# Row-wise refill of the first four expert rooms and column halves for the last four weight transfers

**Profiler page.** The page is one execution under the profiler, slowest core; times in us unless marked ns, Lnnn a source line. Parts: engine busy times, 40 slices in busy tenths (PEclk is TensorE's granted clock), DMA queues, the critical chain, the costliest instruction groups (busy, mean ns, idle before and its releaser), DMA issues.

```text
span 1194.5 us, 16626 instructions
## 1 busy us (share of the span) xinstructions
PE 1098.5 (92%) x6691; PEld 785.0 (66%) x6691; DVE 507.0 (42%) x999; ACT 419.2 (35%) x800; POOL 16.4 (1%) x28
## 2 busy tenths in 40 slices
PE   7999999999999999999999996998978797879786
PEld 6988988888999999798678885332323232323231
DVE  4778774795666555676875323010101000100011
ACT  4667666844666444664345312000100000000000
POOL 3000000000000000000000000000000000000000
PEclk9999999999999999999999997999999999999998
DMA  8735334343465667254241985799999999999995
GB/s 230 247 116 190 116 130 145 128 157 135 148 211 157 176 163 208 83 199 141 72 141 72 361 333 221 295 427 427 428 427 427 429 427 428 427 428 430 424 422 235
DMA packets 95108, 309.45 MB, mean 259 GB/s; under 512 B 6016, under 2 KB 41096, under 8 KB 83080
## 3 DMA queue, kind: packets, MB, share of 16 engines
q1 hardware_dynamic: 94296, 307.42, 66.8%
q0 software_dynamic: 496, 1.07, 0.4%
q10 hardware_dynamic: 256, 0.10, 0.0%
HBM read 307.53 MB, written 1.05 MB: 258 GB/s over the span
## 4 chain that ended last, share of the span: by engine, by line
PE 72%; DMA 23%; DVE 3%; ACT 1%; issue 1%; SPq 1%; ACTq 0%; DVEq 0%
PE bank L438 71%; DMA parts_room<-in_w_up 7%; DMA arena<-in_w_down 4%; DMA parts_room<-in_w_down 3%; DMA arena<-in_w_up 3%; DMA ring<-in_w_down 3%; DMA xh<-in_w_down 2%; SPq L1137 1%; PE bank L671 0%; DMA arena<-in_x 0%; DVE parts L1689 0%; DVE roots_room L1661 0%; DVE hidden_parts L1901 0%; DVE arena L2218 0%; ACT parts L1262 0%
## 5 line engine op out<-in xcount | busy, mean ns | idle before, releaser
L438 PE MATMUL bank<-parts 128*128 128x256 f32 (+1 forms) x2352 | 299.8, 288 | 1.4 <-issue 1.2
L438 PEld LDWEIGHTS bank<-parts 128*128 128x128 f32 x2352 | 288.3, 191 | 15.2 <-issue 12.0
L1262 ACT ACTIVATE parts<-ring 128x512 fp32r<-128x512 f32 x328 | 203.7, 629 | 227.1 <-PE bank L438 218.2
L1689 DVE TENSOR_TENSOR parts<-ring,parts 128x512 fp32r<-128x512 f32 x328 | 218.9, 689 | 120.5 <-ACT parts L1262 118.7
L438 PE MATMUL bank<-hidden_parts,parts 128*128 128x256 f32 x1024 | 164.9, 283 | 0.0
L438 PE MATMUL bank<-arena 128*32 128x512 f32 (+4 forms) x548 | 149.7, 487 | 11.3 <-DMA arena<-in_w_down 2.7
L438 PE MATMUL bank<-arena,roots_room 128*32 128x512 f32 x400 | 131.6, 607 | 15.4 <-DMA ring<-in_w_gate 5.5
L438 PEld LDWEIGHTS bank<-hidden_parts,parts 128*128 128x128 f32 x1024 | 141.4, 192 | 0.1
L2205 DVE TENSOR_TENSOR sqr<-bank,arena 128x512 f32<-128x512 f32 x8 | 5.2, 686 | 273.5 <-ACT arena L1579 273.5
L438 PEld LDWEIGHTS bank<-arena 128*128 128x128 f32 (+2 forms) x548 | 78.8, 194 | 54.1 <-issue 40.8
L438 PE MATMUL bank<-ring,roots_room 128*32 128x512 f32 x224 | 98.2, 600 | 7.8 <-DMA xh<-in_w_up 4.0
(11 more groups left out here) (300 smaller groups left out, 955.3 us busy)
## 6 DMA issues: line engine op xcount, KB each, us to landing
ring<-in_w_in SPq DMA_DIRECT2D x21, 2048.0 KB, 8.0
arena<-in_w_gate SPq DMA_DIRECT2D x14, 2048.0 KB, 34.6
arena<-in_w_down SPq DMA_DIRECT2D x13, 2048.0 KB, 37.1
arena<-in_w_up SPq DMA_DIRECT2D x11, 2048.0 KB, 36.8
ring<-in_w_ff_in SPq DMA_DIRECT2D x8, 2048.0 KB, 7.8
ring<-in_w_ff_out SPq DMA_DIRECT2D x8, 2048.0 KB, 9.0
parts_room<-in_w_up SPq DMA_DIRECT2D x8, 2048.0 KB, 36.8
ring<-in_w_gate SPq DMA_DIRECT2D x7, 2048.0 KB, 35.3
```

The costliest lines, as they stand in the source:

```text
L438: return nc.tensor.matmul(o, lhsT=l, rhs=r, start=first, stop=last)
L1262: A(w_part[0][:, p % PIECES], piece_of(n, p), ACT.Copy).then_inc(S("pieces rounded"), 1)
L1689: X.tensor_tensor(w_part[1][:, p % PIECES], piece_of(n, p), w_part[0][:, p % PIECES].bitcast(F32), ALU.subtract).then_inc(S("pieces split" ...
```

**Starting point.**

| what | value |
|---|---|
| time, median of 3 runs | 1196.36 us (1196.31 to 1196.43) |
| time of the profiled execution | 1196.45 us |
| its span | 1194.5 us |
| TensorE busy | 1098.5 us (92%) |
| VectorE busy / ScalarE busy | 507.0 us / 419.2 us |
| chain that ended last: TensorE / DMA | 72% / 23% |
| read from HBM | 307.53 MB |
| data rate in the 40 slices of the page, slices 26 to 39 | 295, then 422 to 430 GB/s |
| 2 MB transfers of the first layer's input weights (runs of 2 KB), issue to landing, median | 8.0 us |

**Reference program.**

```python
def expert_choice_ffn(u, w_router, w_gate, w_up, w_down):
    b, l, d = u.shape
    cap = CAPACITY_FACTOR * l // N_EXPERTS
    logits = jnp.einsum('bld,de->ble', u, w_router).astype(jnp.float32)
    aff = jax.nn.softmax(logits, axis=-1)
    g, idx = lax.top_k(aff.transpose(0, 2, 1), cap)
    xin = jax.vmap(lambda ub, ib: ub[ib])(u, idx)
    hg = jnp.einsum('becd,edf->becf', xin, w_gate)
    hu = jnp.einsum('becd,edf->becf', xin, w_up)
    eo = jnp.einsum('becf,efd->becd', jax.nn.silu(hg) * hu, w_down)
    weighted = eo * g[..., None].astype(eo.dtype)
    return jax.vmap(lambda ib, wb: jnp.zeros((l, d), wb.dtype).at[ib.reshape(-1)].add(wb.reshape(-1, d)))(idx, weighted)
```

**Change tried.** The first block of the first group is computed row by row over all four experts, and signals after each row. The rooms of the first four units are refilled by sixteen transfers of 512 KB, one for each row and unit, four after each signal. The last four transfers of 2 MB become eight of 1 MB: first the lower 512 columns of the four rows, then the upper ones, in runs of 2 KB. The lower half of the output is summed, copied, spread and stored before the products of the upper half are made; ScalarE takes its half after a signal of its own in every group.

```diff
@@ -344,6 +344,12 @@
         last_loaded = {L2 + 12 + i: S(f"last unit {i} loaded") for i in range(2)}
         moe_loaded = [S(f"expert ring slot {s} loaded") for s in range(MOE_RING)]
 
+        by_rows = range(MOE_RING, MOE_RING + GROUP)
+
+        def last_piece(i):
+            room = moe_room[(LAST_ROWS + i // 2) % MOE_RING]
+            return room[:, UNIT // 2 * (i % 2):UNIT // 2 * (i % 2 + 1)].rearrange("p (e c) -> p e c", c=512)
+
         def moe_slot(n):
             return moe_room[n % MOE_RING].rearrange("p (e j c) -> p e j c", j=RUN, c=D)
 
@@ -987,27 +993,51 @@
 
                 def unit_ready(u):
                     n = first_unit + u
+                    if n in by_rows:
+                        pe.wait_ge(S("rows refilled"), 16 * len(by_rows) * (RUN - 1))
                     pe.wait_ge(moe_loaded[n % MOE_RING], 16 * (n // MOE_RING + 1))
 
 
                 pe.wait_ge(emptied[6], g + ug[6])
                 for b in range(4):
                     pe.wait_ge(emptied[b], g * 2 + ug[b])
-                def block(u, pair, banks, src, q):
+                def product(u, pair, banks, src, q, h, j):
+
+                    k = RUN * q + j
+                    for e in pair:
+                        w = moe_slot(first_unit + u + e)[:, 0, j, 512 * h:512 * h + 512]
+                        last = mm(bank[banks + h][CAP * e:CAP * e + CAP, :], src[:, k, CAP * e:CAP * e + CAP], w,
+                                  k == 0, k == KD - 1)
+                    return last
+
+                def block(u, pair, banks, src, q, lower=""):
 
                     for i in pair:
                         unit_ready(u + i)
                     for h in range(2):
                         for j in range(RUN):
-                            k = RUN * q + j
-                            for e in pair:
-                                w = moe_slot(first_unit + u + e)[:, 0, j, 512 * h:512 * h + 512]
-                                last = mm(bank[banks + h][CAP * e:CAP * e + CAP, :], src[:, k, CAP * e:CAP * e + CAP], w,
-                                          k == 0, k == KD - 1)
+                            last = product(u, pair, banks, src, q, h, j)
+                        if h == 0 and lower:
+                            last.then_inc(S(lower), 1)
                     last.then_inc(S("expert block"), 1)
 
-                block(0, (0, 1), 0, xg, 0)
-                block(0, (2, 3), 0, xg, 0)
+                def first_block_by_rows():
+
+                    for e in range(GROUP):
+                        unit_ready(e)
+                    for j in range(RUN):
+                        for h in range(2):
+                            last = product(0, range(GROUP), 0, xg, 0, h, j)
+                        if j < RUN - 1:
+                            last.then_inc(S("expert row"), 1)
+                        else:
+                            last.then_inc(S("expert block"), GROUP // PAIR)
+
+                if g:
+                    block(0, (0, 1), 0, xg, 0)
+                    block(0, (2, 3), 0, xg, 0)
+                else:
+                    first_block_by_rows()
                 pe.wait_ge(emptied[7], g + ug[7])
                 gather(7, columns(g))
                 block(RUN, (0, 1), 2, xg, 0)
@@ -1036,21 +1066,29 @@
                     pe.wait_ge(emptied[4 + b], g * (3 - b) + (ug[4 + b] + 2 - b))
                 for q in range(KD // RUN):
                     if not (last_group and q):
-                        for pair in ((0, 1), (2, 3)):
-                            block(2 * KD + RUN * q, pair, 4, hhT, q)
-                if last_group:
+                        block(2 * KD + RUN * q, (0, 1), 4, hhT, q)
+                        block(2 * KD + RUN * q, (2, 3), 4, hhT, q, "lower half summed" if q else "")
+
+                def last_pieces(h):
+
                     for j in range(RUN):
-                        k = KD - RUN + j
-                        unit_ready(MOE_UNITS - RUN + j)
-                        for h in range(2):
-                            for e in range(GROUP):
-                                w = moe_room[(first_unit + MOE_UNITS - RUN + j) % MOE_RING].rearrange("p (e c) -> p e c", c=D)
-                                last = mm(bank[4 + h][CAP * e:CAP * e + CAP, :], hhT[:, k, CAP * e:CAP * e + CAP],
-                                          w[:, e, 512 * h:512 * h + 512], False, k == KD - 1)
-                        if j % PAIR:
+                        n = LAST_ROWS + (RUN * h + j) // 2
+                        if h == 1 and j == 2:
+                            pe.wait_ge(S("last piece but one loaded"), 16)
+                        else:
+                            pe.wait_ge(moe_loaded[n % MOE_RING], 16 * (n // MOE_RING + (1 if h and j == 3 else 2)))
+                        for e in range(GROUP):
+                            last = mm(bank[4 + h][CAP * e:CAP * e + CAP, :],
+                                      hhT[:, KD - RUN + j, CAP * e:CAP * e + CAP], last_piece(RUN * h + j)[:, e, :],
+                                      False, j == RUN - 1)
+                        if j == RUN - 1:
+                            last.then_inc(S("expert block" if h else "lower half summed"), 1)
+                        elif h == 0 and j == 1:
                             last.then_inc(S("expert block"), 1)
 
                 for h in range(2):
+                    if last_group:
+                        last_pieces(h)
                     pe.wait_ge(emptied[4 + h], g * (3 - h) + (ug[4 + h] + 3 - h))
                     for t in range(TT):
                         b = 2 * h + t
@@ -1123,6 +1161,19 @@
                     used_at[L2 + 12], used_at[L2 + 13],
                     used_at[L2 + 13],
                     ("logits", 1)]
+            def refill_by_rows():
+
+                for j in range(RUN):
+                    if j < RUN - 1:
+                        sp.wait_ge(S("expert row"), j + 1)
+                    else:
+                        sp.wait_ge(S("expert block"), GROUP // PAIR)
+                    for n in by_rows:
+                        v, e = n // (2 * RUN), n % RUN
+                        rows_of = I[("w_gate_2", "w_up_2")[(n // RUN) % 2]][0, e, P * RUN * v:P * RUN * (v + 1), :].rearrange("(p j) c -> p j c", j=RUN)
+                        sp.dma_start(moe_slot(n)[:, 0, j, :], rows_of[:, j, :])\
+                            .then_inc(S("rows refilled") if j < RUN - 1 else moe_loaded[n % MOE_RING], 16)
+
             for n in range(GROUPS * MOE_UNITS):
                 g, u = n // MOE_UNITS, n % MOE_UNITS
                 key = ("w_gate_2", "w_up_2")[(u // RUN) % 2] if u < 2 * KD else "w_down_2"
@@ -1130,12 +1181,18 @@
                 first = g * GROUP + some * (u % RUN)
                 if n < MOE_RING:
                     sp.wait_ge(S(free[n][0]), free[n][1])
-                else:
+                elif n >= MOE_RING + GROUP:
                     sp.wait_ge(S("expert block"), (n - MOE_RING) // PAIR + 1)
+                if n in by_rows:
+                    continue
+                if n == MOE_RING + GROUP:
+                    refill_by_rows()
                 if n >= LAST_ROWS:
                     rows_of = I[key][0, g * GROUP:(g + 1) * GROUP, D - P * RUN:, :].rearrange("e (p j) c -> p j e c", j=RUN)
-                    sp.dma_start(moe_room[n % MOE_RING].rearrange("p (e c) -> p e c", c=D), rows_of[:, n - LAST_ROWS])\
-                        .then_inc(moe_loaded[n % MOE_RING], 16)
+                    for i in (2 * (n - LAST_ROWS), 2 * (n - LAST_ROWS) + 1):
+                        h, j = i // RUN, i % RUN
+                        sp.dma_start(last_piece(i), rows_of[:, j, :, 512 * h:512 * h + 512])\
+                            .then_inc(S("last piece but one loaded") if i == 2 * RUN - 2 else moe_loaded[n % MOE_RING], 16)
                     continue
                 sp.dma_start(moe_slot(n).rearrange("p e j c -> p e (j c)"), expert_rows(u, I[key][0, first:first + some]))\
                     .then_inc(moe_loaded[n % MOE_RING], 16)
@@ -1579,7 +1636,7 @@
                     A(hs[:, 512 * h:512 * h + 512], bank[h][:, :], ACT.Silu).then_inc(emptied[h], 1)
                 act.wait_ge(S("hh turned"), g * 2 + 1)
                 A(hhT[:, 0:4, :], bank[4][:, :].rearrange("p (k s) -> p k s", k=4), ACT.Copy).then_inc(emptied[4], 1)
-                act.wait_ge(S("expert block"), g * BLOCKS + BLOCKS)
+                act.wait_ge(S("lower half summed"), g + 1)
                 A(eo[:, 0:512], bank[4][:, :], ACT.Copy).then_inc(emptied[4], 1)
 
 
```

**After the run.** Run time went up by 0.79%.

The changed kernel takes 1205.11 us (median of 4 runs, 1204.01 to 1206.17) against 1196.39 us before: the ratio is 1.0079, with a 95% interval of 1.0066 to 1.0093. It is slower by 8.7 us, where 7.0 us less had been forecast. The profiled execution took 1206.08 us.

The account below looks back on a forecast made before the run. Expert-weight transfers, with DMA engines full at about 429 GB/s, were taken to set the time. Start -5.3, rate +1.0 and +1.3, end -4.0 sum to -7.0 us: 1189.4 us, range 1187.0 to 1193.2 us.

Parts of the forecast that it names:

- the start: Start of the expert-weight stream: first row done near 749.2 us, so the stream starts 5.3 us earlier.
- the start moves the end one to one: Expert-weight stream, about 755 to 1180 us: transfers set the time, so the end moves with the stream's start.
- the queue doesn't run dry between rows: First row refills: a row's 2 MB (about 5 us) outlasts the next row's products, so the stream stays fed.
- The rate: Row refills at 409 instead of 429 GB/s cost 1.0 us; column halves at an estimated 385 GB/s, 1.3 us.
- halves as slow as the first layer's loads: Column halves at the end take 8.0 us per 2 MB, giving about 1200 us; chance of slower 0.05.
- The tail: Work behind the last landing: half the products and spreading move under the transfers, 4.0 us less (3.3 to 5.7).

**Why the prediction was wrong.**

**The main cause.** The change makes the kernel slower because its row refills stand behind a wait in the sync engine's program that is not theirs. The refills of the first four rooms are called when the loop reaches the fifth refill (unit 14), after the wait for the third finished block. So the first refill is issued at 766.16 us instead of 754.55 us, though the first row of the four rooms had been used up by about 749.7 us, and the DMA engines stand idle until then: in a window from 746 to 766 us they moved 1 GB/s. All that follows, some 430 us of transfers, most of them at 427 to 429 GB/s, starts 11.6 us later. With the refills called ahead of that wait, and nothing else moved, the kernel took 1189.96 us, 5.0 us less than the kernel before on the same chip; the changed kernel took 1205.11 us, 8.7 us more than the kernel before in its own set of runs. The kernel before, with its first refills held back until the same third block, took 1210.13 us instead of 1195.0 us on the same chip.

The Trainium skill, page "Perfetto Trace Analysis", section "DMA Instruction — HWDGE (DVE, Sync)", has the sequencer wait for an instruction's semaphores first; the descriptors of its transfer are generated only after that. The trace agrees with this: no row transfer is issued before the wait for the third block is over, and all sixteen follow from 766.16 us on, though the rows whose signals they name were over from about 749.7 us on.

**The step that failed: the start.** The prediction took 5.3 us off, because the first row's products are over 3.4 us after the first product, and because, as it took for granted, a transfer is issued as soon as its signal comes. The first half was right in the changed kernel: the row ended at 749.64 us, 3.4 us after 746.23 us, with four experts side by side. The second half didn't hold, because the prediction followed only the signal, from TensorE to the transfer, and did not read what the issuing engine has to get past before it reaches that transfer. The lines were in the diff. With the refills called ahead of the wait the first one came at 749.23 us, 5.3 us ahead of the kernel before. That this is the predicted term to the tenth is in part luck: the first product came at 747.24 us, 1.4 us later than in the kernel before, and the row took 1.75 us at a granted clock of 1.00, where the forecast had 3.35 us at half pace; the two differences nearly cancel.

**That the start moves the end one to one** was right, and it is why the error was so costly. In five profiles (the kernel before, the changed one and three variants), with the first refill between 749.23 and 771.62 us, it takes 427.4 to 429.4 us from there to the last landing; the differences go with the size of the runs, not with the start.

**That the queue doesn't run dry between rows** was right: with the refills called ahead of the wait, the DMA share was 1.02 from 754 to 770 us. In the changed kernel TensorE stood still for 8.1 us at 778.7 us, until a refilled room had landed. With the refills called ahead there is no such wait up to 800 us. It cost nothing at the end: from the first refill to the last landing both took 429.4 us.

**The rate** was forecast to cost 1.0 us for the rows and 1.3 us for the column halves, 2.3 us. Measured, from first issue to last landing, it is 1.9 us for both, and 1.0 us with the column halves alone and the start as before. Runs of 4 KB moved at 409 GB/s and runs of 2 KB at 386 GB/s, against an estimate of 385 GB/s. So the way in which the forecast might have ended on the slower side, halves as slow as the first layer's loads, did not come about; the kernel was slower for another reason.

The Trainium skill, page "DMA: Bandwidth & Descriptors", section "Bandwidth", advises transfers of at least 1 MiB for 75% of the peak. The Trainium skill measured this on transfers that GpSimd issues. The rows here are 512 KB each, issued by the sync engine sixteen in a row, and moved at 409 GB/s, 95% of the 429 GB/s of the large ones; the measurement decides. That it is the queueing behind one another which keeps the rate up is likely, but no run here shows a row transfer by itself.

**The tail** was forecast at -4.0 us, between -3.3 us at the low clock and -5.7 us. The profile of the changed kernel shows -3.8 us. With the column halves alone, at a granted clock of 0.50 behind the last landing, it was -2.8 us, less than the forecast's least: half of the records took more than half of the time, 1.93 us of products against 3.16 us and 3.78 us of spreading against 5.43 us, because the old tail, at 0.63, was not at the low level throughout. The gain depends on the clock that the old tail met: with the old end and a granted clock of 1.00, in the kernel before with its first refills held back, the tail took 9.53 us against 12.43 us. Half of the products and of the spreading do move under the transfers, as said: 8 and 4 records are left behind the last landing instead of 16 and 8.

**The sum.** Forecast: -5.3 + 1.0 + 1.3 - 4.0 = -7.0 us. In the profiles: +11.6 + 1.9 - 3.8 = +9.7 us of the span. With the refills called ahead of the wait: -5.3 + 1.9 - 2.9 = -6.3 us of the span (against a profile from the other set of runs), and -5.0 us in the medians on one chip. What is left open: the four runs of the changed kernel fall into two near 1204.1 us and two near 1206.1 us; the clock in the tail can make such differences, but there is a trace of only one of the four.

**What to carry to other kernels.**

When a change signals a transfer earlier, read the program of the engine that issues it, from the top: everything ahead of it in that queue, waits for other data above all, has to be over first. Where transfers are the limit for hundreds of microseconds, look first at the window in which they stand still before the stream begins, and check after a change at what time the first one was issued: a delay there was not caught up here, and TensorE's busy share over the span (92% before and after) hides it. Smaller transfers that are queued back to back cost little by comparison (here 1.9 us for 16.8 MB in runs of 4 KB and 2 KB).

**Unexpected in the hardware.**

The same tail takes a different time with the clock that TensorE happens to have when the last data lands. In the kernel before, the granted clock from the last landing (1182.07 us) to the last spreading product was 0.63, between its two levels of 1.2 and 2.4 GHz, after waits of 3.1 to 3.2 us for data between short bursts of products: 3.16 us of products, 5.43 us of spreading. In the kernel before with its first refills held back, where the wait before the last products was 1.42 us, it was 1.00: 1.92 us and 3.70 us for the same records. There the low level had come one row earlier: after a wait of 3.19 us the 16 records at 1193.98 us took 3.58 us, at a granted clock of 0.52, and it was over before the last data landed. The difference is 2.9 us of the span, as much as the new end gained behind the last landing at the low clock (2.8 us). What decides in which row the clock falls, these runs don't show.
